# Keys and queries projected by columns and rotated by a shuffle of partitions, in a block of attention, state space and experts

**Profile.** One profiled execution on the slowest core, in us unless ns is written; L12 is line 12 of the kernel. 1 busy time (PEld: TensorE's weight loads), 2 busy tenths in 40 slices (PEclk: granted clock), 3 DMA queues, 4 the chain that ended last, 5 costly groups with the idle time before them and its releaser, 6 DMA issues.

```text
span 1446.2 us, 14861 instructions
## 1 busy us (share of the span) xinstructions
PE 1385.3 (96%) x6176; PEld 600.4 (42%) x6176; DVE 361.2 (25%) x807; ACT 233.5 (16%) x495; POOL 50.4 (3%) x33
## 2 busy tenths in 40 slices
PE   7999999989999999999999999999999999999997
PEld 6887754444444443333333333333333333333332
DVE  5665855124300122111111111111112112111211
ACT  2116532124300121000100010001001001000101
POOL 1502220000000000000000000000000000000000
PEclk9999999999999999999999999999999999999999
DMA  9455321253156369999999999999999999999995
GB/s 361 178 189 190 117 103 44 115 234 117 68 208 270 146 252 427 426 432 433 433 428 431 433 433 427 430 434 431 430 430 429 431 427 431 429 429 432 432 425 221
DMA packets 25824, 475.01 MB, mean 328 GB/s; under 512 B 4176, under 2 KB 5360, under 8 KB 6800
## 3 DMA queue, kind: packets, MB, share of 16 engines
q1 hardware_dynamic: 25728, 474.28, 78.3%
q10 hardware_dynamic: 48, 0.03, 0.0%
HBM read 473.22 MB, written 1.08 MB: 328 GB/s over the span
## 4 chain that ended last, share of the span: by engine, by line
PE 69%; DMA 29%; DVE 1%; ACT 1%; issue 0%; SPq 0%; DVEq 0%
DMA weights<-in_w_gate_up_dram 28%; PE ps L990 23%; PE ps L673 7%; PE ps L1014 6%; PE ps L553 6%; PE ps L756 4%; PE ps L764 4%; PE ps L578 4%; PE ps L527 2%; PE ps L869 2%; PE ps L847 2%; PE ps L1024 2%; PE ps L950 2%; PE ps L604 1%; PE ps L615 1%; DMA weights<-in_w_blocks_dram 1%
## 5 line engine op out<-in xcount | busy, mean ns | idle before, releaser
L990 PE MATMUL ps<-weights,hnT 128*64 128x512 f32 x2000 | 450.9, 606 | 32.0 <-DMA weights<-in_w_gate_up_dram 32.0
L990 PEld LDWEIGHTS ps<-weights,hnT 128*64 128x64 f32 x2000 | 144.8, 139 | 322.4 <-issue 264.7
L1014 PE MATMUL ps<-weights,hnT 128*64 128x512 f32 x1016 | 225.1, 595 | 1.0 <-ACT hnT L1093 1.0
L1093 ACT ACTIVATE hnT<-ps 128x512 f32<-128x512 f32 (+1 forms) x95 | 49.9, 526 | 785.1 <-PE ps L527 562.0
L1703 DVE TENSOR_SCALAR ssmT<-ps 128x512 f32<-128x512 f32 x32 | 22.1, 692 | 473.6 <-PE ps L990 473.6
L1014 PEld LDWEIGHTS ps<-weights,hnT 128*64 128x64 f32 x1016 | 70.1, 137 | 133.3 <-issue 126.8
L673 PE MATMUL ps<-weights,hnT 128*128 128x512 f32 x224 | 98.0, 594 | 0.0
L553 PE MATMUL ps<-hnT,weights 128*128 128x272 f32 x352 | 81.4, 393 | 0.0
L553 PEld LDWEIGHTS ps<-hnT,weights 128*128 128x128 f32 x352 | 66.7, 190 | 14.0 <-issue 0.4
L1093 ACT ACTIVATE arena<-ps 128x512 f32<-128x512 f32 (+5 forms) x89 | 40.7, 494 | 161.4 <-PE ps L673 81.1
L1024 PE MATMUL ps<-hnT 64*128 64x512 f32 x256 | 63.6, 615 | 0.8 <-DVE hnT L1730 0.8
(11 more groups left out here) (224 smaller groups left out, 920.8 us busy)
## 6 DMA issues: line engine op xcount, KB each, us to landing
weights<-in_w_gate_up_dram SPq DMA_DIRECT2D x53, 4096.0 KB, 20.4
weights<-in_w_down_dram SPq DMA_DIRECT2D x28, 4096.0 KB, 17.4
weights<-in_w_blocks_dram SPq DMA_DIRECT2D x28, 2048.0 KB, 7.9
weights<-in_w_gate_up_dram SPq DMA_DIRECT2D x6, 3072.0 KB, 16.8
weights<-in_w_gate_up_dram SPq DMA_DIRECT2D x8, 2048.0 KB, 8.7
weights<-in_w_down_dram SPq DMA_DIRECT2D x4, 2048.0 KB, 15.4
arena<-in_w_gate_up_dram SPq DMA_DIRECT2D x5, 1024.0 KB, 13.5
weights<-in_w_gate_up_dram SPq DMA_DIRECT2D x4, 1024.0 KB, 7.0
```

The lines of the kernel that those rows point to most:

```text
L990: mm = pe.matmul(bank(4 + b)[64 * a:64 * a + 64, :], xe[:, 2 * (k % 4) + k // 4, :], w[:, FF * b + 512 * a:FF * b + 512 * a + 512], start= ...
L1014: mm = pe.matmul(bank(7)[64 * c:64 * c + 64, :], actT[:, P * j + SLOTS * a:P * j + SLOTS * a + SLOTS], pair[kk % 2][:, 512 * c:512 * c + 5 ...
L1093: return nc.scalar.activation(o, i, ACT.Copy)
```

**Timings so far.**

- median of 3 runs: 1452.72 us (1448.02 to 1452.91)
- profiled execution: 1448.05 us, span 1446.2 us, mean granted clock 0.99
- TensorE busy: 1385.3 us (96% of the span)
- VectorE busy: 361.2 us (25%)
- ScalarE busy: 233.5 us (16%)
- DMA: 475.01 MB, mean 328 GB/s
- chain that ended last: PE 69%, DMA 29%, DVE 1%, ACT 1%

**Task.**

```python
hn = rms_norm(h, norm1_g)
q, k, v, qi, ki, wi, z, xs, bm, cm, dt_raw, gate_raw = jnp.split(hn @ w_in, split_points, axis=-1)
q = rope_partial(q.reshape(b, t, 16, 64), pos, 16)      # rotates 16 of the 64 columns of a head: x1*cos - x2*sin, x2*cos + x1*sin, halves of 8
k = rope_partial(k.reshape(b, t, 16, 64), pos, 16)
qi, ki = rope_partial(qi, pos, 16), rope_partial(ki, pos, 16)
attn = indexer_sparse_attention(q, k, v, qi, ki, wi, pos)   # the 64 best real keys of each query by indexer score, and the 16 meta keys
ssm = ssd_branch(z, xs, bm, cm, dt_raw, ...)
h = h + (gate0 * (attn @ w_o_attn) + gate1 * (ssm @ w_o_ssm)) @ w_out
logits = rms_norm(h, norm2_g) @ w_router + b_router         # top 4 of 32, softmax over the 4
for e in range(32):
    gu = tok @ w_gate_up[e] + b_gate_up[e]
    act = (clip(up, -7, 7) + 1) * (min(gate, 7) * sigmoid(1.702 * min(gate, 7)))
    out = out + dense_w[:, e:e+1] * (act @ w_down[e] + b_down[e])
return rms_norm(h + out, final_g)[:, 16:]
```

**Modification.**

- Keys and queries are projected by columns: the weights stand still and hnT moves, so that each of 16 tiles comes out as 128 columns by tokens, as kT and qT want it (272 tokens for keys, with the meta tokens; 256 for queries). There is no turning of them.
- The rotation is done on pairs of those tiles: a stream shuffle brings each partition its partner 8 partitions away, two products with tables of cosine and signed sine (a new DRAM constant, loaded), and a sum. The last pair of query tiles comes after the first scores.
- The values are projected ahead of keys and queries; the meta pass holds the values alone, even and odd k in separate quarters, which VectorE adds.
- The filler of each pair comes one place later.
- The first convolution tile's weights are loaded as two quarters instead of a half, and 16 matmuls of ones come before it.
- Expert choice: the positions of tokens need one VectorE pass less, the softmax weights are made after the first expert's selection, and the first expert's bias no longer waits for its tokens; banks change.
- HELD gets an eighth tile, for expert 25; buffers move to make space (act, actT, xrow, selT, bdn, gf_bc share others').

```diff
 BIASED = 12
-HELD = {18: [("gu", 0)], 19: [("gu", 0)], 20: [("gu", 0)], 21: [("gu", 0)], 22: [("dn", 3)], 23: [("gu", 0)], 24: [("gu", 0)]}
+HELD = {18: [("gu", 0)], 19: [("gu", 0)], 20: [("gu", 0)], 21: [("gu", 0)], 22: [("dn", 3)], 23: [("gu", 0)], 24: [("gu", 0)], 25: [("gu", 0)]}
 LOOPED = min(HELD)
...
-BLOCKS = (["S"] + [f"X{i}" for i in range(6)] + [f"Z{i}" for i in range(4)] + ["QI", "K0", "K1", "V0", "V1", "Q0", "Q1"]
+BLOCKS = (["S"] + [f"X{i}" for i in range(6)] + [f"Z{i}" for i in range(4)] + ["QI", "V0", "V1", "K0", "K1", "Q0", "Q1"]
           + ["G2", "G3"] + [f"OS{i}" for i in range(4)] + ["G0", "G1", "OA0", "OA1", "WO0", "WO1"])
...
         "tri_lt": (part < free),
-        "slots": np.tile((SLOTS * np.arange(4)[:, None] + free % SLOTS).reshape(1, -1), (P, 1)),
+        "slots": np.tile((UNROUTED + SLOTS * np.arange(4)[:, None] + free % SLOTS).reshape(1, -1), (P, 1)),
         "causal": (free <= part),
...
         at += a.shape[1]
-    return np.concatenate([a.astype(np.float32) for a in parts.values()], axis=1), where
+    angle = np.zeros((P, T_ALL), np.float32)
+    rotated = part[:, 0] % HD < ROT
+    angle[rotated] = ang.T[part[rotated, 0] % HALF]
+    sign = np.where(part % HD < HALF, -1.0, 1.0)
+    turned = np.stack([np.cos(angle), sign * np.sin(angle)], axis=1)
+    return np.concatenate([a.astype(np.float32) for a in parts.values()], axis=1), where, turned.astype(np.float32)
 def build(nc, x, x_t, cols_in, heads_in, w_small, w_blocks, w_router, b_router, w_gate_up, b_gate_up, w_down, b_down, final_g, out):
-    table, where = constants()
+    table, where, turned_rope = constants()
     const_dram = nc.inline_tensor(table, name="const_table")
+    rope_dram = nc.inline_tensor(turned_rope, name="rope_table")
     sums_dram = nc.dram_tensor("decay_sums", (GROUPS, GH * SEQ), F32, kind="Internal")
...
     carve = carver(arena)
-    kraw = split(carve(3 * D), 3)
+    spare = carver(carve(3 * D))
+    rope_cols = split(spare(2 * T_ALL), 2)
+    swapped = split(spare(2 * T_ALL), 2)
+    vmeta_odd = spare(D)
     qiraw = split(carve(RT * 512), RT)
...
     vraw = split(carve(3 * D), 3)
-    qraw = split(carve(RT * D), RT)
+    carve(RT * D)
     attnT = arena[:, 4096 + 3 * D:4096 + 5 * D].rearrange("p (k t) -> p k t", k=KD)
...
     xe = split(xe_flat, KD)
-    actT = hnT.rearrange("p k t -> p (k t)")[:, 512:1024]
-    y_sb = hnT.rearrange("p k t -> p (k t)")[:, 1024:1536]
-    selT = hnT.rearrange("p k t -> p (k t)")[:, 1536:1792]
+    y_sb = hnT.rearrange("p k t -> p (k t)")[:, 512:1024]
+    bdn = hnT.rearrange("p k t -> p (k t)")[:, 1024:2048]
+    selT = pick.rearrange("p t e -> p (t e)")
     late = ssmT.rearrange("p k t -> p (k t)")
...
     selw = split(late[:, 128:384], 2)
-    gmin, sig, upc, act = (late[:, 512 + 512 * i:1024 + 512 * i] for i in range(4))
-    xrow = late[:, 2560:3072]
-    one_hot = split(late[:, 2560:2560 + 96 * OVERFLOW_MAX], OVERFLOW_MAX)
+    gmin, sig, upc = (late[:, 512 + 512 * i:1024 + 512 * i] for i in range(3))
+    act, actT, xrow = upc, sig, y_sb
+    gf_bc = late[:, 2048:3072]
+    one_hot = split(arena[:, 2048:2048 + 96 * OVERFLOW_MAX], OVERFLOW_MAX)
     junk2 = [split(late[:, D * t:D * t + D], 2) for t in range(RT)]
...
     end = arena.shape[1]
-    free_gu = [arena[:, 4096:6144], arena[:, end - 4096:end - 2048], arena[:, end - 2048:end],
+    free_gu = [arena[:, 4096:6144], arena[:, end - 6144:end - 4096], arena[:, end - 4096:end - 2048], arena[:, end - 2048:end],
                arena[:, 2048:4096],
...
         if j < 4:
-            return weights[:, SLOT:2 * SLOT].rearrange("p (h k c) -> p h k c", h=2, k=KD)[:, j // 2, k, P * (j % 2):P * (j % 2) + P]
+            return weights[:, SLOT:2 * SLOT].rearrange("p (j k c) -> p j k c", j=4, k=KD)[:, j, k, :]
         return wslot(f"X{j // 4}")[:, k, P * (j % 4):P * (j % 4) + P]
...
         i = int(name[-1]) if name[-1].isdigit() else 0
-        return {"S": (small_ps, 1), "X": (conv_ps, 4 * i + 4), "Z": (z_ps, 2 * i + 2), "K": (kmeta_ps, 1), "V": (kmeta_ps, 1),
-                "Q": (proj_ps, 2 if name == "QI" else 12 + 2 * i), "G": (gate_ps, 2 * (GATE_ORDER.index(i) if name[0] == "G" else 0) + 2), "OS": (os_ps, 2 * i + 2),
+        return {"S": (small_ps, 1), "X": (conv_ps, 4 * i + 4), "Z": (z_ps, 2 * i + 2), "K": (proj_ps, 10 + 4 * i), "V": (kmeta_ps, 1),
+                "Q": (proj_ps, 2 if name == "QI" else 18 + 4 * i), "G": (gate_ps, 2 * (GATE_ORDER.index(i) if name[0] == "G" else 0) + 2), "OS": (os_ps, 2 * i + 2),
                 "OA": (oa_ps, 3 + i), "WO": (wo_ps, i + 3)}[name if name == "S" else name[:-1]]
...
                     load_sums(1)
-                if name in ("K0", "K1"):
+                if name == "V1":
+                    sp.wait_ge(y_read, 4)
+                    sp.dma_start(rope_cols, rope_dram[:, :, :]).then_inc(rope_in, 16)
+                if name in ("V0", "V1"):
                     g = 2 + int(name[1])
...
                     sp.dma_start(br_bc, b_router[0].partition_broadcast(P)).then_inc(late_in, 16)
-                    sp.dma_start(bdn[0:EXPERTS, :], b_down[0]).then_inc(late_in, 16)
-                    sp.dma_start(gf_bc, final_g.partition_broadcast(P)).then_inc(late_in, 16)
                     load_down(0, 0, upper)
-                    load_held(held_gu[0:3])
+                    load_held(held_gu[0:4])
                 if n >= RING:
...
                 if name == "S":
-                    sp.dma_start(weights[:, SLOT:SLOT + SLOT // 2], w_blocks[0, :, 0:SLOT // 2]).then_inc(x0_in, 16)
+                    for j in range(2):
+                        quarter = slice(SLOT // 4 * j, SLOT // 4 * j + SLOT // 4)
+                        sp.dma_start(weights[:, SLOT + quarter.start:SLOT + quarter.stop], w_blocks[0, :, quarter]).then_inc(x0_in[j], 16)
                     sp.dma_start(const[:, :], const_dram[:, :]).then_inc(const_in, 16)
...
             load_gate_up(0, 0, lower)
+            sp.wait_ge(gate_ps, KD)
+            sp.dma_start(bdn[0:EXPERTS, :], b_down[0]).then_inc(bdn_in, 16)
             sp.wait_ge(os_ps, 8)
+            sp.dma_start(gf_bc, final_g.partition_broadcast(P)).then_inc(gf_in, 16)
             load_held(held_dn)
...
             sp.wait_ge(uT_ps, RT)
-            load_held(held_gu[3:4])
+            load_held(held_gu[4:5])
             sp.wait_ge(*used_up("WO0"))
...
             sp.wait_ge(logit_ps, 2)
-            load_held(held_gu[4:5])
+            load_held(held_gu[5:6])
             sp.wait_ge(hn2_ok, RT)
             sp.wait_ge(scat_ps, 1)
-            load_held(held_gu[5:])
+            load_held(held_gu[6:])
             for first, last in FIRST_TILES:
...
+            pe.wait_ge(zeroed, 3)
+            for i in range(16):
+                pe.matmul(bank(0)[:, 0:P], ones, ones, start=True, stop=True)
             for j in range(CONV_TILES):
-                if j == 0:
-                    pe.wait_ge(x0_in, 16)
+                if j < 2:
+                    pe.wait_ge(x0_in[j], 16)
                 elif j == 2 or j % 4 == 0:
...
-            turn_banks = [6, 7, 1] + [6, 7, 0, 1] * 2 + [0, 1, 0, 1]
+            def column_proj(m):
+                n = step[0]
+                step[0] += 1
+                name, width = ("K%d" % (m // 4), T_ALL) if m < KD else ("Q%d" % (m // 4 - 2), SEQ)
+                loaded(pe, name)
+                pe.wait_ge(proj_ok, n - 3)
+                for k in range(KD):
+                    mm = pe.matmul(bank(2 + n % 4)[:, 0:width], wslot(name)[:, k, P * (m % 4):P * (m % 4) + P], hnT[:, k, T_ALL - width:T_ALL],
+                                   start=(k == 0), stop=(k == KD - 1))
+                mm.then_inc(proj_ps, 1)
+            turn_banks = [6, 7, 1]
             turns = [0]
...
-            def turn_keys(ks):
-                for k in ks:
-                    turned([(slice(0, N_META), kraw[0:N_META, 2, P * k:P * k + P]), (real(0), kraw[:, 0, P * k:P * k + P]),
-                            (real(1), kraw[:, 1, P * k:P * k + P])])
-            def turn_queries(k):
-                turned([(at(2 * i + t), qraw[:, t, P * (k + i):P * (k + i) + P]) for i in range(2) for t in range(RT)])
             rows_proj("QI", 0)
...
             pe.wait_ge(groot_ok, GROUPS)
-            rows_proj("K0", 0)
+            rows_proj("V0", 0)
             pe.wait_ge(z_used, 2 * GROUPS)
...
             turned([(at(t), qiraw[:, t, 3 * P:4 * P]) for t in range(RT)])
-            rows_proj("K0", 1)
+            rows_proj("V0", 1)
             pe.wait_ge(turn_ok, 3)
...
             index_scores(1, range(2), 0, 0)
-            rows_proj("K1", 0)
+            rows_proj("V1", 0)
             pe.wait_ge(relu_ok, 1)
             index_scores(1, range(2, 4), 2, 6)
-            rows_proj("K1", 1)
-            for name in ("V0", "V1"):
-                for t in range(RT):
-                    rows_proj(name, t)
+            rows_proj("V1", 1)
             pe.wait_ge(relu_ok, 2)
-            for k in range(KD):
```

(181 more changed lines are left out.)

**Outcome.** New time over old: 0.9866, so faster.

| | before | after |
|---|---|---|
| median | 1452.82 us (1448.02 to 1453.04, 4 runs) | 1431.03 us (1429.47 to 1432.74, 4 runs) |
| ratio | | 0.9866, 95% interval 0.985 to 0.9883 |
| span of the profiled execution | 1446.2 us | 1430.7 us |
| TensorE busy | 1385.3 us | 1379.7 us |

The ratio is worth 19.5 us (17.0 to 21.8) of 1452.8; the two medians themselves differ by 21.8 us, the far end of that interval. Fourteen further executions of the kernel before, beside the experiments, took 1448.3 to 1453.3 us, with medians of 1449.9 and 1450.6. The two profiled executions lie only 15.5 us apart: the one before (1448.05) took as long as the shortest execution of its kernel, the one after (1432.74) was the longest of its four.

A forecast was written before the change was run, and what follows sets the result against it. TensorE was taken to set the pace up to the experts, their weight stream (DMA 98%, 421 GB/s) from about 531 us. Minus 11, 3, 1.5 and 2.5 sum to minus 18 us: 1452.7 to about 1434, range 1424 to 1446.

The forecast's parts named there:

- the attention part: Key and query projection up to the scores, ahead of the experts: its terms together were to save 11 us.
- sixteen column tiles against eight row tiles: Key and query projections: eight row tiles at 55.2 us become sixteen column tiles at 57.1 us, plus 1.9.
- turning of keys and queries: Ahead of the scores: 24 key turns at 4.2 us and 16 query turns at 1.8 us go, minus 6.0.
- pass for the meta rows: Projection of the 16 meta rows, 6.99 us, left with two names instead of four: minus 3.5 us.
- wait between the first and second scores: TensorE's 3.0 us wait gets a 3.46 us column tile in front; with the first scores' wait, minus 3.5 us.
- wait ahead of the first scores: First scores no longer wait for turned queries; with the wait ahead of the second scores, minus 3.5 us.
- The strongest rival of the prediction: Key and query rotation: slow shuffle makes VectorE hold up scores and heads, ending at 1462 us; slower was given 0.05.
- Start: First convolution tile, 5.86 us instead of 3.68: warmed and with its load cut in two, minus 3 us.
- Expert choice: Ahead of the first expert: two VectorE passes and small work leave the path, part the 1.6 us wait; minus 1.5.
- Held tile: Experts' weight stream: 1 MB is loaded earlier, where DMA is partly idle; 1.05 MB at 421 GB/s, minus 2.5 us.
- savings ahead of the experts reach the end in full: Expert 1's load starts only when the first expert frees its buffers, so time saved earlier should reach the end.

**Why the prediction was right, and which terms were mis-sized.**

**The outcome.** A fall from 1452.7 to about 1434 us was forecast, within 1424 to 1446; it came out at 1431.0, ratio 0.9866 (0.985 to 0.9883), that is 19.5 us by the ratio (the medians differ by 21.8) where 18 were forecast.

**The main cause is the attention part.** TensorE paces the kernel up to the experts, and this part takes work and waiting off it. Alone, with the old start, the old expert choice and seven held tiles, it made the kernel 13.1 us faster (ratio 0.991), and in its trace the stretch from the second convolution tile to the first expert's first matmul was 12.9 us shorter (502.79 against 515.66). Forecast for it were 11 us. From the chains of before and after:

| term | forecast | traces |
|---|---|---|
| sixteen column tiles against eight row tiles | +1.9 | +2.4 (53.70 + 3.65 against 8 x 6.87) |
| turning of keys and queries | -6.0 | -6.0 (2.12 + 2.13 + 0.87 + 0.87) |
| pass for the meta rows | -3.5 | -3.4 (6.99 to 3.56) |
| wait between the first and second scores | -3.0 | -3.0 |
| wait ahead of the first scores | -0.5 | -0.8 |
| slow clock behind those waits | none | -1.7 (8.76 to 7.06) |

They sum to -12.5; 0.4 us of the 12.9 is not assigned. The step that failed is the missing last term: the wait was priced by its own length. In both traces of the kernel before the granted clock read 0.81 over the 9 us behind it, and the projection there took 8.76 us where its equals took 7.06; with the column projections it took 7.06. The removed turning was tested by itself: put back as idle transposes, it moved the first scores by 5.99 us and the first expert by 5.98. The wait too: with the last query tile moved ahead of the first scores, TensorE waited 3.0 us again, and the first expert came 2.9 us later. In that trace the clock stayed at 1.00, so the 1.7 us are not shown to come from the wait of 3.0 us alone; what the old order adds, a wait of 0.8 us just before or the turning ahead of it, was not separated, and two untraced executions of that kernel took 4.3 us more at a lower mean granted clock (0.987 and 0.988 against 0.992 and 0.993). The cause of the slow clock stays open; that it was there, and is gone, is what the traces show.

**The strongest rival of the prediction,** a shuffle over partitions several times slower than other passes, so that VectorE holds up the scores, did not come. The groups of VectorE instructions of the changed kernel, 250 to 310 us (count | busy us, mean ns | idle before):

```profile
L1573 DVE TENSOR_TENSOR arena<-arena 128x544 f32<-128x544 f32 x4 | 2.9, 725 | 0.1
...
L1572 DVE STREAM_SHUFFLE arena<-arena 128x512 f32<-128x512 f32 x4 | 2.9, 724 | 0.0
...
L1573 DVE TENSOR_TENSOR arena<-arena 128x512 f32<-128x512 f32 x4 | 2.8, 693 | 0.1
```

The shuffle costs 724 ns where a product of the same width costs 693, so a pair of tiles is rotated in about 3 us while TensorE needs 7 us to make the next pair. The Trainium skill, "VectorE: DVE Perf Modes", "The perf-mode tier table", puts the shuffle and the float32 product on the same lowest tier; the trace agrees.

**Start, forecast -3:** 2.2 us from a first convolution tile at 3.68 us, warmed, instead of 5.86, and 0.8 us from weights loaded as two quarters instead of a half. It came out smaller. The second convolution tile began at 15.9 to 16.5 us with the old start (three traces) and at 15.6, 13.5, 13.2 and 13.5 us with the new one: minus 2.2 between the means, but minus 0.5 in the profiled execution after. The reasoning that warming gives the tile its full clock was too simple. In the profiled execution it took 5.38 us, after 2.5 us in which TensorE stood idle between the warming and the landing of the weights; with half as many warming matmuls again, until the weights landed, it took 3.67 us in one trace. The idle time alone is not shown to be the cause, as 2.4 us of it left 3.93 us in two other traces. The quarters landed earlier in most traces only: the first tile started at 9.77 us in the profiled execution and at 8.8 to 9.1 in three others, against 9.75 to 10.0 with the half, 0.6 us between the means.

**Expert choice, forecast -1.5** for VectorE passes and small work that leave the path ahead of the first expert. From the kernel with the attention part alone to the whole change, the stretch from the second convolution tile to the first expert fell from 502.79 to 501.11 us: minus 1.7. The expert choice was not changed by itself. TensorE's wait ahead of the first gather was 0.9 us instead of 1.6:

```profile
PE ps L959 <- DVE ssmT L1685: 0.9, 1, 0.9
```

**Held tile, forecast -2.5** for 1 MB that leaves the stream of the experts' weights. With it taken out again the kernel took 1434.36 instead of 1431.03 us. The stretch from the first expert's first matmul to the start of the last scatter took 903.4 us on average with eight held tiles (903.0 to 904.0, four traces) and 906.1 with seven (905.1 to 906.6, four traces): 2.7 us for 1 MB.

**That savings ahead of the experts reach the end in full** held: the same stretch with seven held tiles took 905.1 us with the attention part and 906.0 and 906.5 us without it, so the weight stream gave nothing back.

The parts sum to 12.9 + 1.7 + 2.7 + 2.2 = 19.5 us, what the ratio gives. That they meet to the tenth is partly luck: the experts' stretch alone scatters by 1.0 to 1.5 us between traces of the same number of held tiles, and the interval of the ratio is 17.0 to 21.8 us. The forecast's 18 us were also nearer than its terms: 1.9 us too little for the attention part, 0.8 too much for the start.

**What to carry to other kernels.**

Read what stands behind a wait as well as the wait: where a projection is slower there than its equals of the same shape, look at the granted clock, as filling the gap may save both (here 3.0 and 1.7 us). Where TensorE sets the pace and VectorE has slack, a layout that makes TensorE write its result as the next matmul wants it pays even if the projection itself costs 2.4 us more; the turning (6.0 us) and its waits go. Cut a trace at points that repeat (here to 0.1 us) and compare stretches: parts of 2 or 3 us of a time that scatters by 3 to 5 us can still be assigned.

**What was not expected of the hardware.**

- A single wait of 3.0 us left the granted clock at 1.00 in the one trace of it, while a wait of 0.8 and then 3.0 us, with TensorE busy for 2.19 of 6 us, was followed by 0.81 over 9 us in both traces.
- The same 16 warming matmuls took 5.24, 5.50, 6.08 and 6.67 us in four traces. Followed by 2.4 to 2.5 us of idleness they left the first tile at 3.93 us in two of them and at 5.38 us in another (granted clock 0.54 over its first 3.2 us). The Trainium skill, "TensorE: Matmul & The Clock Gate", "What's actually happening", calls the number of slow matmuls at a kernel's start variable from run to run; these traces agree.
- The profile's granted clock read 1.00 over the first tile of the kernel before, which took 5.86 us against 3.67 us in the fastest trace: at a kernel's start the durations tell more than that column.
- From VectorE's last instruction to the end of the span, the store of the last 512 KB took 3.0 to 3.1 us in five traces and 4.8 to 5.3 us in three, with no difference in the code there.
